# A state-space layer inside a fused encoder, rearranged head by head, with row groups on TensorE

**Profiler page.** One profiled execution on the slowest core, in us unless ns is written; L12 is line 12 of the kernel. 1 busy time (PEld: TensorE's weight loads), 2 busy tenths in 40 slices (PEclk: granted clock), 3 DMA queues, 4 the chain that ended last, 5 costly groups with the idle time before them and its releaser, 6 DMA issues.

```text
span 2219.6 us, 34287 instructions
## 1 busy us (share of the span) xinstructions
PE 2195.8 (99%) x13930; PEld 2042.0 (92%) x13930; DVE 830.9 (37%) x1430; ACT 477.2 (22%) x811; POOL 409.7 (18%) x249
## 2 busy tenths in 40 slices
PE   8999999999999999999999999999999999999998
PEld 7999999999999999999999999999998997888887
DVE  7840121213222111148647433233311463453634
ACT  6510222222222111111111111111101022333332
POOL 0122221212122222222222212221221210000000
PEclk9999999999999999999999999999999999999999
DMA  9422315143242433342322224444443665564552
GB/s 375 132 81 100 143 56 174 52 145 106 77 149 85 160 131 127 134 136 78 105 81 83 89 73 127 135 131 135 129 138 136 223 202 218 172 249 158 200 205 94
DMA packets 167948, 306.44 MB, mean 138 GB/s; under 512 B 28572, under 2 KB 110108, under 8 KB 164272
## 3 DMA queue, kind: packets, MB, share of 16 engines
q1 hardware_dynamic: 159792, 288.86, 38.5%
q10 hardware_dynamic: 8064, 16.25, 2.2%
HBM read 246.97 MB, written 76.92 MB: 146 GB/s over the span
## 4 chain that ended last, share of the span: by engine, by line
PE 95%; DMA 2%; DVE 1%; SPq 1%; ACT 1%; issue 0%; POOL 0%; DVEq 0%; POOLq 0%; ACTq 0%
PE G L955 22%; PE G L957 22%; PE G L956 22%; PE G L1329 3%; PE G L1331 3%; PE G L1330 3%; PE X L1330 2%; PE X L1331 2%; PE X L1329 2%; PE X L1093 1%; PE X L1306 1%; DMA orw<-w_out_t 1%; PE X L1053 1%; PE X L1084 1%; PE X L1202 1%; PE X L1177 1%
## 5 line engine op out<-in xcount | busy, mean ns | idle before, releaser
L955 PE MATMUL G<-hhi,whi 128*128 128x384 f32 x2832 | 965.4, 341 | 0.3 <-POOL wlo L931 0.3
L957 PE MATMUL G<-hhi,wlo 128*128 128x384 f32 x2832 | 949.8, 335 | 0.0
L956 PE MATMUL G<-hlo,whi 128*128 128x384 f32 x2832 | 949.5, 335 | 0.0
L955 PEld LDWEIGHTS G<-hhi,whi 128*128 128x128 f32 x2832 | 532.6, 188 | 21.6 <-issue 13.4
L956 PEld LDWEIGHTS G<-hlo,whi 128*128 128x128 f32 x2832 | 533.0, 188 | 0.8
L957 PEld LDWEIGHTS G<-hhi,wlo 128*128 128x128 f32 x2832 | 532.5, 188 | 0.0
L929 POOL CAST whi<-wr 128x1024 fp32r<-128x1024 f32 x115 | 125.3, 1090 | 1371.2 <-PE G L957 1163.5
L931 POOL TENSOR_TENSOR wlo<-wr,whi 128x1024 fp32r<-128x1024 f32 x115 | 279.3, 2429 | 9.2
L1346 ACT ACTIVATE ev<-G 128x384 f32<-128x384 f32 x162 | 79.2, 489 | 743.1 <-PE G L957 731.7
L2165 DVE TENSOR_TENSOR olo<-orw,ohi 128x1024 fp32r<-128x1024 f32 x96 | 112.5, 1221 | 158.8 <-ACT ohi L1590 158.2
L1590 ACT ACTIVATE ohi<-orw 128x1024 fp32r<-128x1024 f32 x96 | 95.4, 1050 | 169.6 <-PE X L1331 60.1
(11 more groups left out here) (385 smaller groups left out, 1937.5 us busy)
## 6 DMA issues: line engine op xcount, KB each, us to landing
wr<-w_in_t SPq DMA_DIRECT2D x118, 512.0 KB, 5.5
orw<-w_out_t SPq DMA_DIRECT2D x96, 512.0 KB, 5.5
u_scratch<-ev SPq DMA_DIRECT2D x174, 192.0 KB, 1.9
x_lo<-x_t SPq DMA_DIRECT2D x7, 1536.0 KB, 11.9
xin<-x_all SPq DMA_DIRECT2D x9, 1024.0 KB, 12.9
yr<-y_scratch SPq DMA_DIRECT2D x12, 768.0 KB, 7.8
xo<-x_all SPq DMA_DIRECT2D x3, 3072.0 KB, 11.8
kT<-k_cache_t SPq DMA_DIRECT2D x8, 1024.0 KB, 7.4
```

The lines of the kernel that those rows point to most:

```text
L955: mm(G[:, j, 0:GC], whi[:, kh, k], hhi[:, kk, hs], start=(kk == 0), stop=False)
L956: mm(G[:, j, 0:GC], whi[:, kh, k], hlo[:, kk, hs], start=False, stop=False)
L957: return mm(G[:, j, 0:GC], wlo[:, kh, k], hhi[:, kk, hs], start=False, stop=(kk == 15))
```

**Timings so far.**

| | before |
|---|---|
| median of 3 runs | 2218.66 us |
| profiled execution, its own time / its span | 2221.71 us / 2219.6 us |
| TensorE (PE) busy | 2195.8 us, 99%, 13930 instructions |
| VectorE busy | 830.9 us, 37%, 1430 instructions |
| ScalarE / GpSimd busy | 477.2 us, 22% / 409.7 us, 18% |
| chain that ended last | PE 95%, DMA 2%, DVE 1% |
| granted clock of TensorE, mean | 0.998 |

**Task.**

```python
# S5, per group g: 64 complex states p, 16 channels c
bu = einsum('gpc,bsgc->bsgp', bb, ug)            # bb complex, bu[:, 0] += ab * s0
x  = associative_scan(x[s] = ab * x[s-1] + bu[s])
y  = einsum('gcp,bsgp->bsgc', C_re, x_re) - einsum('gcp,bsgp->bsgc', C_im, x_im)
y  = gelu(y + D_skip * u)
# mLSTM, the state of one stream and head after its 16 steps
C_new = decay * C + einsum('bhs,bhsv,bhsk->bhvk', ws, v, k)
```

**Patch.** S5 takes one head as a unit: the rows of a product are 16 channels times eight steps. `u8` holds the input that way, loaded in eight transfers. The kernel inside the block is computed from `Bb` and `Wc`, evicted into a zero-padded row `Kpad`, stored to `kd` in HBM and loaded back in eight shifted transfers as a block-triangular 128 x 128 matrix `Tz` for each head. The two heads of a pair lie in rows 0 to 63 and 64 to 127, so the kernel, the input and the readout are matmuls on 64 rows. In the streams' update two streams share 32 rows, and four matmuls on 32 rows each replace two on 128. SyncE waits for the kernel, the store and then issues the shifted loads between its weight loads. The number of chained VectorE steps per f goes from 99 to 86.

```diff
+            def load_toeplitz(f):
+                sp.wait_ge(k5_ev, f + 1)
+                for st in range(4):
+                    sp.dma_start(kd[2 * st:2 * st + 2].rearrange("a c n -> c a n"),
+                                 Kpad[32 * st:32 * st + 16, :, :]).then_inc(kd_out, 16)
+                sp.wait_ge(kd_out, 64 * f + 64)
+                for t in range(LC):
+                    sp.dma_start(Tz[16 * t:16 * t + 16, :, :],
+                                 kd.rearrange("h c n -> c h n")[:, :, 16 * t:16 * t + 128]).then_inc(tz_in, 16)
...
 # TensorE, S5
-                    for hf in range(2):
-                        for st in range(4):
-                            last = tr(X[...], AC[:, ri, st, 4 - 4 * hf:8 - 4 * hf]..., ident[:, :])
-                for st in range(4):
-                    for t in range(LC):
-                        mm(o, AC[:, 0, st, t], BC[:, 1, 0, st], start=True, stop=False)
-                        last = mm(o, AC[:, 1, st, t], BC[:, 1, 1, st], start=False, stop=True)
+                for ri in range(2):
+                    for st in range(4):
+                        for a in range(2):
+                            last = mm(X[32 * st:32 * st + 32, 3 + a, 0:128], Bb[head_rows(a), ri, st],
+                                      Wc[head_rows(a), ri, st, 0:LC]..., start=(ri == 0), stop=(ri == 1))
+                for ri in range(2):
+                    for st in range(4):
+                        last = tr(X[:, ri, 128 * st:128 * st + 128], Vt[:, ri, st]..., ident[:, :])
...
-                        for hf in range(2):
-                            mm(X[:, ri, NC * st:NC * st + NC] ..., VT[:, ri, 4 * hf + st], u4[st][:, 3 + 4 * hf, :], ...)
...
-                for bk, c0, i0, i1 in Y5_BANKS:
-                    for hf in range(2):
-                            for st in range(4):
-                                last = mm(X[32 * st:32 * st + 32, bk, ...], Kt[:, hf, st], u4[st][:, ...], ...)
+                        for bank, c0, n in input_places(ri, st):
+                            for a in range(2):
+                                last = mm(X[head_rows(a), bank, c0:c0 + n.stop - n.start], VT[:, ri, st, head_rows(a)],
+                                          u8[:, 2 * st + a, n], start=True, stop=True)
                 gemms(32 + 3 * f, 2, S5_CUTS[f], 3)
...
-                    for i in range(i0, i1):
-                        for ri in range(2):
-                            for st in range(4):
-                                last = mm(X[32 * st:32 * st + 32, bk, ...], AC[:, ri, st, i], XS[:, ri, st, :], ...)
+                pe.wait_ge(tz_in, 128 * f + 128)
+                    for st in group:
+                        for a in range(2):
+                            mm(output_place(st, a), Tz[:, 2 * st + a], u8[:, 2 * st + a], start=True, stop=False)
+                        for ri in range(2):
+                            for a in range(2):
+                                last = mm(output_place(st, a), Wc[head_rows(a), ri, st, 1:LC + 1]...,
+                                          XS[head_rows(a), ri, st], start=False, stop=(ri == 1))
...
 # TensorE, the streams' update
-                for hf in range(2):
-                    last = mm(X[:, hf], vn1[:, h, 0:128],
-                              wkm[:, 4 * hf:4 * hf + 4].rearrange("p b k -> p (b k)"), start=True, stop=True)
+                for r in range(4):
+                    two = slice(32 * r, 32 * r + 32)
+                    places = ((X[:, 2, 258:386], 0, 1), (X[:, 3, 258:386], 1, 2)) if r == 3 else ((pair_bank(r), 0, 2),)
+                    for place, e0, e1 in places:
+                        last = mm(place, vn1[two, h, 0:128], wkm[two, e0:e1].rearrange("p e k -> p (e k)"), start=True, stop=True)
```

More of the change, by code:

```diff
@@ L53, in encoder_program @@
     gS5 = dram("s5_gelu", [4, 128, LC * NC])
+    kd = dram("s5_kernels", [8, 16, 15 * 16])
     top = ExitStack()
@@ L186, in encoder_program @@
         st4 = ExitStack()
[L187 to L191, removed]
+        Bb = sb(st4, "Bb", [128, 2, 4, 32])
+        Kpad = sb(st4, "Kpad", [128, 2, 15 * 16])
+        u8 = sb(st4, "u8", [128, 8, NC])
+        Wc = sb(st4, "Wc", [128, 2, 4, LC + 1, 16])
+        Vt = sb(st4, "Vt", [128, 2, 4, LC, 16])
+        VT = sb(st4, "VT", [128, 2, 4, 128])
+        Tz = sb(st4, "Tz", [128, 8, 128])
+        T1 = sb(st4, "T1", [128, 8, NC])
         E5 = sb(st4, "E5", [128, 2, 4, NCP + 1])
         XS = sb(st4, "XS", [128, 2, 4, NC])
-        u4.insert(2, XS[:, :, :, :].rearrange("p r s n -> p (r s) n"))
-        wq = sb(st4, "wq", [128, 2, 4, 32])
-        BC = sb(st4, "BC", [128, 2, 2, 4, 32])
+        BC = sb(st4, "BC", [128, 2, 2, 4, 16])
+        w5 = sb(st4, "w5", [128, 4 * (LC + 1) * 16])
         s0 = sb(st4, "s0", [128, 2, 4, 8])
[L199 to L202, removed]
+        dD = sb(st4, "dD", [128, 2, 16])
+        SX = sb(st4, "SX", [128, 2, 2, 4, 8])
+        FO = sb(st4, "FO", [128, 2, 4, 9])
+        Va = Vt[:, :, :, :, :].rearrange("p r s t c -> p r s (t c)")
+        Vb = VT[:, :, :, :]
         st4.close()
@@ L216, in encoder_program @@
         wsm = sb(st5, "wsm", [128, 4, NSTR])
+        wsp = sb(st5, "wsp", [128, 4, 2])
         st5m = ExitStack()
@@ L227, in encoder_program @@
         qm = sb(st5f, "qm", [128, NSTR * (128 + DT)])
-        wkm = sb(st5f, "wkm", [128, NSTR, 128])
+        wkm = sb(st5f, "wkm", [128, 2, 128])
         cnat = sb(st5f, "cnat", [128, 2, NSTR, 128])
-        sb(st5f, "place_of_CT", [128, 1404])
+        sb(st5f, "place_of_CT", [128, 2172])
         ct8.append(sb(st5f, "ct81", [128, NSTR, 129]))
@@ L324, in encoder_program @@
         x5_mm = sem("x5_mm")
-        u4_in = [sem(f"u4_in{st}") for st in range(4)]
+        u8_in, kd_out, tz_in = sem("u8_in"), sem("kd_out"), sem("tz_in")
         ca_done = sem("ca_done")
@@ L329, in encoder_program @@
         t1_done = sem("t1_done")
-        toep_mm = sem("toep_mm")
         g5_stored = sem("g5_stored")
@@ L436, in outbank, with pair_bank, head_rows, input_places @@
             return X[:, a] if c % 2 == 0 else G[:, a]
+        def pair_bank(r):
+            return (X[:, 0, 0:256], X[:, 1, 0:256], X[:, 4, 256:512])[r]
+        def head_rows(a):
+            return slice(64 * a, 64 * a + 64)
+        def input_places(ri, st):
+            if st < 3:
+                return ((ri, NC * st, slice(0, NC)),)
+            if ri == 0:
+                return ((2, 0, slice(0, NC)),)
+            return ((0, 3 * NC, slice(0, 64)), (1, 3 * NC, slice(64, NC)))
+        def output_place(st, a):
+            return X[:, 3 + a, NC * st:NC * st + NC] if st < 3 else X[:, 1 + a, 0:NC]
         class Chain:
@@ L660, in _, with load_u8, store_gelu @@
             sp.wait_ge(so_mm, 19)
[L663 to L667, removed]
+            def load_u8(f):
+                for t in range(LC):
+                    sp.dma_start(u8[16 * t:16 * t + 16, :, :],
+                                 uT[f].rearrange("(h c) (i n) -> i c h n", h=8, i=LC)[LC - 1 - t]).then_inc(u8_in, 16)
+            def load_toeplitz(f):
[4 more added lines that the diff above has]
+                sp.wait_ge(kd_out, 64 * f + 64)
+                for t in range(LC):
+                    sp.dma_start(Tz[16 * t:16 * t + 16, :, :],
+                                 kd.rearrange("h c n -> c h n")[:, :, 16 * t:16 * t + 128]).then_inc(tz_in, 16)
+            def store_gelu(f):
+                for t in range(LC):
+                    sp.dma_start(gS5[f].rearrange("(h c) (i n) -> i c h n", h=8, i=LC)[t],
+                                 T1[16 * t:16 * t + 16, :, :]).then_inc(g5_stored, 16)
             def load_bc(f):
@@ L674, in load_s0 @@
                 sp.dma_start(s0[:, :, :, :], s5_s0[:, :, ds(4 * f, 4), :]).then_inc(s5_in, 16)
-                sp.dma_start(dD, s5_d[:, ds(4 * f, 4), :].rearrange("c s n -> c (s n)")).then_inc(s5_in, 16)
+                sp.dma_start(dD[:, :, :], s5_d[:, f]).then_inc(s5_in, 16)
             def load_chunk(c, s):
@@ L685, in s5 @@
                 sp.wait_ge(t1_done, 3 * f + 3)
-                load_u4(f, 2)
+                load_u8(f)
                 gemms(32 + 3 * f, 0, S5_CUTS[f], 3)
                 gemms(32 + 3 * f, 1, S5_CUTS[f], 3)
+                load_toeplitz(f)
                 for n, (t, kh, j) in enumerate(gemm_segs(2, S5_CUTS[f], 3)):
                     if n == 2 and not last:
-                        sp.wait_ge(ca_done, f + 2)
+                        sp.wait_ge(ab_done, f + 1)
                         load_bc(f + 1)
-                        sp.wait_ge(toep_mm, f + 1)
-                        for st in (0, 1, 3):
-                            load_u4(f + 1, st)
                     gemm(32 + 3 * f + t, kh, j)
                 sp.wait_ge(xs_done, f + 2)
-                sp.dma_start(s5_last[:, :, ds(4 * f, 4), :], FO).then_inc(g5_stored, 16)
+                sp.dma_start(s5_last[:, :, ds(4 * f, 4), :], FO[:, :, :, :]).then_inc(g5_stored, 16)
                 if not last:
```

(213 more changed lines are left out.)

**Estimate beforehand.** TensorE was taken to bound the kernel where the change acts. Four S5 rounds save 33 us and the streams' update 4.5 us: 2218.7 - 33 - 4.5 = about 2181 us; predicted 2182 us, range 2173 to 2200.

**Outcome.** The edit saved 1.2% of the run time.

| | before | after |
|---|---|---|
| median | 2218.75 us (4 runs, 2218.31 to 2218.93) | 2192.97 us (4 runs, 2191.37 to 2194.98) |
| profiled execution, its own time / its span | 2221.71 / 2219.6 us | 2191.37 / 2189.7 us |
| TensorE busy, instructions | 2195.8 us (99%), 13930 | 2166.2 us (99%), 13058 |
| VectorE busy | 830.9 us | 788.1 us |
| granted clock of TensorE | 0.998 | 0.999 |

The ratio of the times is 0.9882, with a 95% interval of 0.9871 to 0.9894: 25.8 us less. The time lies inside the range that was given, but 11 us above the forecast of 2182 us.

What follows compares the result with a forecast made beforehand.

Steps and rivals of the forecast that it cites:

- TensorE bounds the stage, so what it is spared comes off the end: In S5, matmuls run back to back without waits, so time spared on TensorE should come off the end almost whole.
- VectorE keep ahead: Over the changed kernel, VectorE has fewer steps and should keep ahead; no size given.
- Two 64-row matmuls run side by side: In S5, from attention scores: two 64-row matmuls of 512 columns take 1.04 us together, about 1.7 us one after the other.
- a change without pairing: In S5, if 64-row matmuls do not pair, a round saves only about 5 us, 20 us in all.
- The input at "about 1.05 us": The input of an S5 round: nine places of paired 64-row matmuls, about 1.05 us.
- The block's own part (`Tz` times the input) and the readout at 1.96 + 1.96 us: In an S5 round: eight full matmuls with `Tz`, 1.96 us, and eight pairs for the readout, 1.96 us.
- The smaller terms: Transposes 0.88 us and block kernel about 0.5 us an S5 round; streams' update 4.5 us less over four heads.
- The danger named, weight loads held up by the trip of `Tz` through HBM: SyncE waits while weight loads queue; TensorE held 12 us each round would give about 2229 us; chance of slower 0.05.

**Why the prediction was right, and what it mis-sized.**

The main cause of the measured 25.8 us is TensorE's own time in S5: a round of its small products fell from 14.54 to 9.06 us (transposes 1.75 to 1.02 us, block kernel 1.41 to 0.60 us, input 4.28 to 2.12 us, the block's own part and the readout 7.10 to 5.32 us). The last two rounds came 84.36 instead of 90.07 us apart, and the four together spare 21.5 us. The streams' update of mLSTM gave another 3.8 us (a head 14.47 instead of 15.42 us).

**TensorE bounds the stage, so what it is spared comes off the end: right, but for 1.3 us.** The parts add up: 25.3 us by the trace, 25.8 us between the medians. With the streams' update alone put back, a head took 15.43 us again and the kernel 2197.4 us; its ratio to the kernel before was 0.9901 in place of 0.9882, with intervals that overlap, so the head's time carries this. The prediction also had VectorE keep ahead. In the last two rounds it did. In the first two the transposes waited 0.46 and 0.85 us for its powers, and the chain of waits runs through it there; before the change TensorE waited for VectorE nowhere in S5.

**Two 64-row matmuls run side by side: right, and shown.** The prediction took this from two matmuls of the attention scores. With the matmuls of the two heads put one after the other the input took 3.88 instead of 2.12 us a round, and the kernel's ratio to the one before rose from 0.9882 to 0.9912 (2199.9 us). With eight instructions of one head before eight of the other in the readout, sixteen took 1.77 instead of 1.18 us. For the block kernel and for the 32-row groups of the update no run took the pairing away. The time alone would not have shown it: the prediction put a change without pairing at 20 us in S5, which with 4.5 us for the update is about 2194 us, nearer to the measured 2193 us than its own 2182 us. That the measured time came so close to this price is chance; pairing worked, and other terms took back what it gave.

**The input at "about 1.05 us": mis-sized by half, 2.12 us measured.** The prediction had written that a float32 matmul of 144 columns is two instructions of 0.122 us, and then priced its nine pairs of matmuls by one instruction each. Eight times 144 columns are 16 instructions a head, 1.95 us, side by side with the other head's; with 0.2 us for the change of shape that is 2.15 us. That is 1.07 us a round, 4.3 us of the 11 us missed.

**The block's own part (`Tz` times the input) and the readout at 1.96 + 1.96 us: mis-sized, 5.32 us measured.** The 32 steps of 0.122 us were right; the changes of tile shape had no term. Full-width and 64-row matmuls alternate for each of four states, seven changes inside the readout, and each costs 0.2 us: four full-width instructions take 0.49 us after others of their shape and 0.69 us after 64-row ones. That is 1.4 us a round, 5.6 us in all. With the same matmuls in an order with half the changes, counting the one to the weights behind the readout (four instead of eight), the rounds came 0.79 us closer, 83.57 us apart. The price stood in the trace before the change: the weight matmul behind the block kernel, whose tiles had 32 columns, counts 0.37 us there (1170.57 us), and the next one 0.17 us (1170.94 us).

The Trainium skill says under "TensorEngine Tiling (Array Packing)", section Key Properties, that changing the tiling mode drains TensorE; this case's trace agrees in that the weights of the new shape start loading only with its first matmul, and it puts 0.2 us on each change. How that time divides between emptying the array and loading the weights was not measured.

**The smaller terms: near.** The transposes took 1.02 us for 0.88 us forecast, the block kernel 0.60 for 0.5 us, and the update saved 3.8 us for 4.5 us, since its new shape also costs changes (the weight matmul after it counts 0.38 instead of 0.28 us).

**The danger named, weight loads held up by the trip of `Tz` through HBM: did not come.** The trace shows that `Tz` landed 30 us before its first use in the round looked at, and TensorE waits in S5 neither for it nor for a weight. That is read from the trace alone.

**What to carry to other kernels.**

Where TensorE is the bound, count small matmuls as instructions times their pitch (the time from one start to the next), per pair that can run side by side, and add a term for each change of tile shape; here it was 0.2 us, more than the 0.122 us of a whole 144-column instruction. Keep matmuls of one shape together, or turn every second group around so that like meets like, and end in the shape of what follows. Partners on other rows need not be neighbours, but they must be near: four instructions apart still paired fully, eight only in part.

**What the runs showed of the hardware that was not expected.**

Matmuls on other rows started ahead of earlier ones that were still queued. With all eighteen input instructions of one head put before the eighteen of the other, the first one of the second head started at 1171.47 us, and the last three of the first head only at 1171.52, 1171.57 and 1171.65 us. Four instructions of one head before four of the other in the readout took 0.70 us, as in alternation (0.69 us); in program order, even if the first of the second head ran beside the last of the first, it would be seven steps of 0.122 us and 0.2 us for the change of shape, 1.05 us. Eight before eight took 1.77 us, twelve to thirteen steps and the change, beside the sixteen steps of serial work and the eight of full pairing. So the reach was about four instructions in all three places; whether it is a count of instructions, of weight loads or something else was not tried. The Trainium skill says under "TensorE: Matmul & The Clock Gate", section The mechanism, that matmuls start and end strictly in program order. The runs here do not agree for the starts of matmuls on different rows: the measured starts and steps can't be had in that order.

A change of tile shape cost the same 0.2 us over and over: both phases of the readout, into 64 rows and back to full width, took 0.69 us for work of 0.49 us, and the weight matmul after the input or readout counted 0.37 us where it otherwise counts 0.17 us. In the readout it cost the same where the next matmuls wrote to another place of the output as where they went on with the same sum, so it does not come from adding to one sum.
